# Heads' taps in four groups with two key tiles split by VectorE, and the last layer's weight buffers handed from stage to stage

**Profile.** The page is one execution under the profiler, slowest core; times in us unless marked ns, Lnnn a source line. Parts: engine busy times, 40 slices in busy tenths (PEclk is TensorE's granted clock), DMA queues, the critical chain, the costliest instruction groups (busy, mean ns, idle before and its releaser), DMA issues. The chain is left out here.

```text
span 3554.0 us, 43827 instructions
## 1 busy us (share of the span) xinstructions
PE 3368.8 (95%) x15788; PEld 2677.8 (75%) x15788; DVE 2444.9 (69%) x2047; ACT 1643.0 (46%) x1630; POOL 799.6 (22%) x484
## 2 busy tenths in 40 slices
PE   6999996999999899999799999999999999999998
PEld 4847873888888684797378888878777788888886
DVE  6977777888898698677789888867534333333335
ACT  5234443788888623544378888843323210100001
POOL 0202200111111020220011111115441145535442
PEclk9999998999999999999899999999999999999999
DMA  4110056999999211005699999941102111111111
GB/s 190 40 61 20 8 206 248 390 399 391 399 393 386 99 41 65 18 9 190 256 371 401 391 402 390 395 165 50 42 30 78 36 65 47 57 37 47 59 35 59
DMA packets 126875, 618.90 MB, mean 174 GB/s; under 512 B 17472, under 2 KB 26176, under 8 KB 77632
## 3 DMA queue, kind: packets, MB, share of 16 engines
q1 hardware_dynamic: 116768, 584.95, 42.3%
q0 software_dynamic: 8928, 32.51, 3.4%
q10 hardware_dynamic: 1088, 0.26, 0.0%
HBM read 572.58 MB, written 40.89 MB: 173 GB/s over the span
## 5 line engine op out<-in xcount | busy, mean ns | idle before, releaser
L2140 DVE TENSOR_TENSOR ex_lo<-ex_raw,ex_hi 128x2048 fp32r<-128x2048 f32 x320 | 727.2, 2289 | 115.0 <-ACT ex_hi L2074 112.2
L2074 ACT CAST ex_hi<-ex_raw 128x2048 fp32r<-128x2048 f32 x316 | 604.9, 1915 | 123.4 <-PE psum L1996 117.4
L1994 PE MATMUL psum<-ex_hi,xe_hi 128*128 128x512 f32 x1024 | 403.5, 394 | 1.3 <-DVE xe_lo L2145 1.3
L1995 PE MATMUL psum<-ex_lo,xe_hi 128*128 128x512 f32 x1024 | 400.3, 391 | 0.0
L1996 PE MATMUL psum<-ex_hi,xe_lo 128*128 128x512 f32 x1024 | 400.2, 391 | 0.0
L576 DVE SCALAR_TENSOR_TENSOR mix<-y,lcols,mix 128x1024 f32<-128x1024 f32 x186 | 274.3, 1477 | 6.1
L1994 PEld LDWEIGHTS psum<-ex_hi,xe_hi 128*128 128x128 f32 x1024 | 193.4, 189 | 41.3 <-issue 2.1
L469 PE MATMUL psum<-hn_hi,up_hi 128*128 128x512 f32 x704 | 218.3, 391 | 6.6 <-DVE hn_lo L2242 6.5
L1996 PEld LDWEIGHTS psum<-ex_hi,xe_lo 128*128 128x128 f32 x1024 | 193.3, 189 | 40.5
L1995 PEld LDWEIGHTS psum<-ex_lo,xe_hi 128*128 128x128 f32 x1024 | 193.5, 189 | 39.0
L436 POOL TENSOR_SCALAR up_hi<-first_w 128x1024 fp32r<-128x1024 f32 x42 | 116.6, 2777 | 456.7 <-PE psum L469 456.7
(11 more groups left out here) (478 smaller groups left out, 7363.8 us busy)
## 6 DMA issues: line engine op xcount, KB each, us to landing
ex_raw<-w_experts_dram SPq DMA_DIRECT2D x320, 1024.0 KB, 7.5
first_w<-w_experts_dram SPq DMA_DIRECT2D x64, 1024.0 KB, 8.1
mix<-w_ada_dram SPq DMA_DIRECT2D x64, 512.0 KB, 4.3
first_w<-w_gate_up_dram SPq DMA_DIRECT2D x44, 512.0 KB, 3.2
first_w<-w_in_dram SPq DMA_DIRECT2D x42, 512.0 KB, 3.2
rt_ada<-w_ada_dram SPq DMA_DIRECT2D x32, 512.0 KB, 7.8
wd_raw<-w_down_dram SPq DMA_DIRECT2D x11, 1024.0 KB, 6.6
ada_w<-w_ada_dram SPq DMA_DIRECT2D x8, 1024.0 KB, 18.5
```

Source lines behind the costliest of these rows:

```text
L1994: pe.matmul(bank(out), x_hi, h[:, k, :], start=first, stop=False)
L1995: pe.matmul(bank(out), x_hi, r[:, k, :], start=False, stop=False)
L2074: act.copy(hi[j % PARTS][:], raw[j % RAW][:]).then_inc(w_hi, 1)
L2140: dve.tensor_tensor(lo[j % PARTS][:], raw[j % RAW][:], hi[j % PARTS][:].bitcast(F32), ALU.subtract).then_inc(w_lo, 1)
```

**Timings so far.**

| what | value |
|---|---|
| median of three | 3554.67 us |
| the profiled execution's own time | 3555.84 us |
| its span in the profile | 3554.0 us |
| TensorE (PE) busy | 3368.8 us, 95% |
| VectorE (DVE) busy | 2444.9 us, 69% |
| ScalarE (ACT) busy | 1643.0 us, 46% |
| GpSimd (POOL) busy | 799.6 us, 22% |
| granted TensorE clock, mean | 0.974 of full speed |

**Reference program.**

```python
# first block, twice (DEPTH = 2): attention and convolution mixer, then experts
h = rms_norm(x, norm1_g[l]) * (1.0 + scale1) + shift1
proj = jnp.einsum('bsd,dk->bsk', h, w_in[l])
attn_out = mla_group(c_q, c_kv, k_rope, cos, sin, ...)     # 4 heads, q and k normed per head
conv_out = conv_group(conv_u, conv_w[l], ...)              # 31 taps, 512 channels
mix = jnp.einsum('bsk,kd->bsd', jnp.concatenate([attn_out, conv_out], axis=-1), w_out[l])
x = x + gate1 * mix
x = x + gate2 * expert_choice_ffn(h2, w_router[l], w_gate[l], w_up[l], w_down[l])

# second block, once
proj = jnp.einsum('bsd,de->bse', xn, w_in[l])
o_hg = hgrn2_mix(q, f_logit, i_v, g, lb_all[l], hg_norm_w[l])
o_lru = rglru_mix(lru_x, lru_gate, ...)
h = h + jnp.einsum('bse,ed->bsd', jnp.concatenate([o_hg, o_lru], axis=-1), w_out[l])
hn = rms_norm_2(h, ffn_norm_w[l])
gate, up = jnp.split(jnp.einsum('bsd,df->bsf', hn, w_gate_up[l]), 2, axis=-1)
h = h + jnp.einsum('bsf,fd->bsd', jax.nn.silu(gate) * up, w_down[l])
return rms_norm_2(h, final_norm_w)
```

**Patch.** In `heads` the 24 taps of VectorE are cut 10, 3, 9, 2 instead of 10, 6, 8, with the last two between the second pair of cosines and its rotation. The high parts of the key tiles of two heads go from ScalarE to VectorE, which computes them and their low parts ahead of the low part of the last key tile. In the last layer the buffers of the split weights are one set for all stages. The first output weight tile is split in `mixers`, by ScalarE and VectorE after the sixth block, and the first feed-forward weight tile in `mix_out`, by GpSimd. ScalarE's table is loaded at the end of `mix_out` instead of the start of `feed_forward`.

```diff
-HEADS_TAPS = (10, 6, 8)
+HEADS_TAPS = (10, 3, 9, 2)
...
-        def split_tensors(tag, K, ctx):
+        def split_tensors(tag, K, ctx, parts=None):
...
-                w[part] = [sb(f"{tag}_{part}{b}", [P, K, P], F32R, ctx) for b in range(2)]
+                w[part] = parts[part] if parts else [sb(f"{tag}_{part}{b}", [P, K, P], F32R, ctx) for b in range(2)]
...
 # heads, ScalarE
                         high(turn_order[3])
                         root(1, 1 + len(tiles))
-                        for i in (1, 2):
-                            high(turn_order[i])
...
 # heads, VectorE
                         cosines(1)
+                        taps(HEADS_TAPS[3])
                         rotate(1)
...
                         rope_low(3)
+                        dve.wait_ge(prod, len(tiles))
+                        for n, i in enumerate((1, 2)):
+                            h = turn_order[i]
+                            dve.tensor_scalar(k_hi[:, h, :], k_nope[:, h, :], 1.0, None, ALU.mult).then_inc(hi_after, 1)
+                            dve.wait_ge(hi_after, n + 1)
+                            dve.tensor_tensor(k_lo[:, h, :], k_nope[:, h, :], k_hi[:, h, :].bitcast(F32), ALU.subtract).then_inc(k_split, 1)
                         low(turn_order[3], 2)
...
-                        low(turn_order[1], 3)
-                        low(turn_order[2], 4)
...
 # mix_out
                         for b in range(2):
                             sp.wait_ge(w["split"][b], 2 * (DT // 2) + 1)
-                            sp.dma_start(w["raw"][b][:], tile_of(A["w_gate_up"])(b)).then_inc(next_in, 16)
-                        sp.wait_ge(next_in, 32)
+                            sp.dma_start(w["raw"][b][:], tile_of(A["w_gate_up"])(b)).then_inc(next_in[b], 16)
+                        for b in range(2):
+                            sp.wait_ge(next_in[b], 16)
+
+                    @block.gpsimd
+                    def _(pool):
+                        pool.wait_ge(next_in[0], 16)
+                        pool.wait_ge(w["done"][0], DT // 2 + 1)
+                        pool.tensor_scalar(w["hi"][0][:], w["raw"][0][:], 1.0, None, ALU.mult).then_inc(next_hi, 1)
+                        pool.wait_ge(next_hi, 1)
+                        pool.tensor_tensor(w["lo"][0][:], w["raw"][0][:], w["hi"][0][:].bitcast(F32), ALU.subtract).then_inc(next_lo, 1)
...
-                        for b in range(2):
-                            act.sem_inc(w["split"][b], 1)
-                        first_hi(act, w, 0)
+                        act.sem_inc(w["split"][0], 3)
+                        act.sem_inc(w["split"][1], 1)
...
                             square(n)
+                        act.preload_act_table_set(LOG_EXP)
...
-                        first_lo(dve, w, 0)
...
 # mixers, ScalarE and VectorE, in the loop over blocks t
+                            if t == LT + 1:
+                                act.wait_ge(next_in, 16)
+                                act.copy(parts["hi"][0][:], first_w[:, 0, :, :]).then_inc(next_hi, 1)
...
+                            if t == LT + 1:
+                                dve.wait_ge(next_hi, 1)
+                                dve.tensor_tensor(parts["lo"][0][:], first_w[:, 0, :, :], parts["hi"][0][:].bitcast(F32),
+                                                  ALU.subtract).then_inc(next_lo, 1)
...
 # feed_forward
-                        for b in range(2):
-                            pool.sem_inc(w["split"][b], 1)
+                        pool.sem_inc(w["split"][0], 3)
+                        pool.sem_inc(w["split"][1], 1)
...
-                        act.preload_act_table_set(LOG_EXP)
-                        first_hi(act, w, 0)
...
-                        first_lo(dve, w, 0)
```

More of the change, by code:

```diff
@@ L495, in linear @@
                         pe.wait_ge(inputs, k + 1)
-                        mm = products(pe, 4 * b, w["hi"][b][:, k, :], w["lo"][b][:, k, :], x_hi[:, k, :], x_lo[:, k, :],
-                                      k == 0, k == K - 1)
+                        mm = products(pe, 4 * b, w["hi"][b][:, k, :], w["lo"][b][:, k, :], x_hi(k), x_lo(k), k == 0, k == K - 1)
                     if part:
@@ L752, in lat_spreads @@
                             spread_columns(pe, banks(2), lat_rstd[:, i, :]).then_inc(lat_spread, 1)
-                        linear(pe, h_hi, h_lo, DT, w, 1, h_ready)
+                        linear(pe, lambda k: h_hi[:, k, :], lambda k: h_lo[:, k, :], DT, w, 1, h_ready)
                         for b in range(2):
@@ L793, in heads @@
                          "back", "rows_copied", "spread_done", "q_scaled", "turned", "cos_part", "sin_part", "roped", "k_done", "rope_rounded",
-                         "parts", "hi_rounded", "k_split", "rope_split", "conv_step")
+                         "parts", "hi_rounded", "hi_after", "k_split", "rope_split", "conv_step")
                 (w_in, sq_done, lat_done, summed, prod, raw_done, v_prod, v_copied, row_rooted, root_turned, inverted,
                  back, rows_copied, spread_done, q_scaled, turned, cos_part, sin_part, roped, k_done, rope_rounded,
-                 parts_done, hi_rounded, k_split, rope_split, conv_step) = [sem("hd_" + n) for n in names]
+                 parts_done, hi_rounded, hi_after, k_split, rope_split, conv_step) = [sem("hd_" + n) for n in names]
                 zeroed = sem("hd_zeroed")
@@ L1555, in _, with mix_out @@
                         inverse_norms(act, r, sum_bank, sq_sum)
-        def mix_out(tag, tiles, rows, back):
+        def mix_out(tag, tiles, rows, parts, back):
             with ExitStack() as ctx:
-                w = split_tensors(tag, DT, ctx)
+                w = split_tensors(tag, DT, ctx, parts)
                 mix_hi, mix_lo = (sb(f"{tag}_mix_{n}", [P, DT, S], F32R, ctx) for n in ("hi", "lo"))
                 sq = sb(f"{tag}_sq", [P, 2, S], F32, ctx)
-                hi_done, lo_done, x_back, sq_done, sq_added, next_in = [sem(f"{tag}_{n}") for n in (
-                    "hi_done", "lo_done", "x_back", "sq_done", "sq_added", "next_in")]
+                hi_done, lo_done, x_back, sq_done, sq_added, next_hi, next_lo = [sem(f"{tag}_{n}") for n in (
+                    "hi_done", "lo_done", "x_back", "sq_done", "sq_added", "next_hi", "next_lo")]
+                next_in = [sem(f"{tag}_next_in{b}") for b in range(2)]
                 with nc.Block() as block:
@@ L1601, in _ @@
                             square(n)
+                        act.preload_act_table_set(LOG_EXP)
                     @block.tensor
                     def _(pe):
-                        linear(pe, mix_hi, mix_lo, DT, w, DT // 2, lo_done)
+                        linear(pe, lambda k: mix_hi[:, k, :], lambda k: mix_lo[:, k, :], DT, w, DT // 2, lo_done)
                     @block.vector
@@ L2211, in s2 @@
                 return scols[:, SC[name][0]:SC[name][1]]
[L2213 to L2224, removed]
+            with ExitStack() as outer:
+                parts = {n: [sb(f"w2_{n}{b}", [P, DT, P], F32R, outer) for b in range(2)] for n in ("hi", "lo")}
+                with ExitStack() as ctx:
+                    mix = sb("mix2", [P, DT, S], F32, ctx)
+                    lru = x[:, 0:LT, :]
+                    with ExitStack() as before:
+                        qfg = sb("qfg", [P, 3, HG, S], F32, before)
+                        last = sb("hg_last", [P, HG, NCH], F32, before)
+                        v, xc, kd = x[:, LT:LT + HG, :], mix[:, 0:LT, :], mix[:, LT:LT + HG, :]
+                        project2(mix, qfg, xc, lru, v, kd, last, parts, s2)
+                        mixers(qfg, v, kd, last, parts, s2)
+                    mix_out("so", tile_of(A["w_out_2"]), lambda k: lru[:, k, :] if k < LT else mix[:, k, :], parts,
+                            lambda sp, a, b: sp.dma_start(x[:, a:b, :], x_rows[a * P:b * P, :].rearrange("(k p) s -> p k s", p=P)))
+                feed_forward(s2("ffn_norm"), parts)
             final_norm(out, s2("final"))
@@ L2243, in gain_lo, with project2 @@
                                          op0=ALU.mult, op1=ALU.subtract).then_inc(lo_done, 1)
-        def project2(mix, qfg, xc, lru, v, kd, last, s2):
+        def project2(mix, qfg, xc, lru, v, kd, last, parts, s2):
             q, f, g = (qfg[:, i, :, :] for i in range(3))
@@ L2249, in project2 @@
                 xn_hi, xn_lo = (sb("xn_" + n, [P, DT, S], F32R, ctx) for n in ("hi", "lo"))
-                w = split_tensors("p2", DT, ctx)
+                w = split_tensors("p2", DT, ctx, parts)
                 scale, gain = sq_sum, s2("mix_norm")
@@ L2300, in gate_products @@
                                 mm.then_inc(prod, 1)
-                        linear(pe, xn_hi, xn_lo, DT, w, n_pairs, lo_done,
+                        linear(pe, lambda k: xn_hi[:, k, :], lambda k: xn_lo[:, k, :], DT, w, n_pairs, lo_done,
                                after=[(x_pair + 1 + j, lambda j=j: gate_products(j)) for j in range(LT)])
@@ L2520, in _, with mixers @@
```

(15 more changed lines are left out.)

**Estimate beforehand.** TensorE, busy 95% of the span, bounds the kernel, so only its idle time can pay. Heads 9.6 us, output product 1.1 us and feed-forward start 2.4 us sum to 13 us: 3541.5 us, range 3536 to 3547.

**After the run.** New time over old: 0.9957, so close to no change.

The changed kernel takes 3538.38 us (median of five, 3538.19 to 3540.82), against 3554.67 us before: 16.3 us less, a ratio of 0.9957 with a 95% interval of 0.9947 to 0.9967, or 11.7 to 18.8 us less. The 3554.67 us before are the median of five executions as well. The forecast was 3541.5 us.

A forecast was written before the change was run, and what follows sets the result against it.

The forecast's parts named there:

- the tail of heads: End of heads: filling VectorE's idle 2.70 us with work that closed the stage gains net 1.2 to 1.6 us per layer.
- The reciprocal's term: Heads, both layers: with 3 taps in place of 6, TensorE's 3.48 us wait vanishes; gain 3.5 us per layer.
- least certain part: TensorE's low clock after each pause, which may shorten or shift by one or two us.
- the four moved instructions: End of heads, VectorE: two low parts (2.35 us) and two roundings (0.76 us each), 3.9 us, start in the idle 2.70 us.
- strongest rival: VectorE and GpSimd slow each other in heads' tail, lower clock lasts longer at four stage starts: 3560 us; no separate chance.
- The other half of the rival: Moved pauses leave TensorE at its lower clock for longer at four stage starts, eating the gain; no separate chance.
- The starts of the last two stages: Last layer: output product loses a 1.04 us cast, 1.1 us; feed-forward start loses 1.28 us table load and a cast, 2.4 us.
- The places that receive the moved work: Last layer: the new places of the moved casts and table load are idle, to within some tenths.

**Why the prediction was right.**

The forecast was 3541.5 us, in 3536 to 3547, and the kernel took 3538.38 us, against 3554.67 us before. The direction and the place of the gain were right. The clock behind the wait in heads was left out of the sum, and the tail of heads and the loss in the mixers were mis-sized the other way, so part of the closeness is luck.

**The main cause** of the gain is that VectorE computes the reciprocal of the key norms after 3 taps of its second group in place of 6. Before, six taps stood ahead of it, and TensorE stood still for 3.48 us in each of the first two layers until it came. With the taps cut 10, 3, 9, 2 alone the kernel took 3546.32 us against 3554.69 us, 8.4 us less, and both waits were gone. With two taps moved to the same later place but the reciprocal left behind six taps (10, 6, 6, 2), the kernel took 3554.54 us, and the wait was 3.5 us again in both layers. In both kernels VectorE has the same 24 taps; only how many of them stand ahead of the reciprocal differs.

**The reciprocal's term** was forecast at 2 x 3.5 = 7.0 us and measured 8.4 us; the interval, 5.3 to 11.7 us, can't tell the two apart, but the traces can. The wait also cost TensorE its clock in some places. The forecast named the low clock after pauses as its least certain part and gave it no term. The windows view shows it for the first layer, first before, then after the change (window, us, busy us and number of instructions of TensorE's matmuls, its weight loads, VectorE, ScalarE and GpSimd, then the granted clock as a share of full speed, the DMA share and GB/s); the window starts within 0.5 us of the transposes:

```profile
223.00:228.00 5.00, 4.91 (x14) 2.86 (x15) 4.89 (x5) 1.97 (x3) 0.00 (x0) 0.66 0.00 0
```

```profile
219.00:224.00 5.00, 5.00 (x19) 2.60 (x18) 4.89 (x5) 3.52 (x6) 0.00 (x0) 1.00 0.00 0
```

After the wait, part of the 5 us ran at the lower of the two levels, 1.2 GHz in place of 2.4 GHz: 14 matmuls in 4.91 us busy against 19 in 5.00 us. The transposes and the six value products behind them took from 223.09 to 228.29, 5.20 us, and after the change from 219.41 to 223.00, 3.59 us: 1.6 us more of gain in this layer. A fall of the clock doesn't follow each time. Three kernels keep the wait (the one before, the one with the taps cut 10, 6, 6, 2, and the one with only the last layer's edits), each in two layers: in four of these six places the six value products took 4.1 to 4.4 us, in two of them 2.88 us. In the four kernels without the wait (the whole change, heads alone, the taps alone, and the whole change with a split of the last layer one block later) they took 2.88 us in all eight places. By these counts the clock adds 4/6 x 2 x 1.6 = 2.1 us to the 7.0 us of the waits, an estimate of 9.1 us beside the 8.4 us measured. The Trainium skill, "TensorE: Matmul & The Clock Gate", section "What's actually happening", has the same two levels, and says that the activity monitor runs freely and that where the clock changes therefore depends on where the first matmul lands in its window. The traces agree in that the place varies: the same 3.5 us wait was followed by the lower clock four times out of six. That the monitor's phase is the reason was not tested.

**The tail of heads** was forecast at 1.2 to 1.6 us per layer. In the traces TensorE's pause between heads and attention fell from 3.80 to 2.76 us, 1.04 us per layer, a little less than forecast. By the medians the kernel with all of heads changed (3543.17 us) is 3.1 us below the one with the taps alone, which is within the noise. The forecast let the four moved instructions push the rest back by 1.2 us; the first low part behind them began 4.04 us after VectorE's work before them had ended, where the one behind the wait had begun after 2.70 us, so the push was 1.34 us. The second rounding took 0.89 us where the first took 0.69 us, and the second low part 1.30 us where the first took 1.23 us, both while GpSimd was at work on the queries. That fits half of the forecast's strongest rival, that VectorE and GpSimd slow each other there, but no run separates it. The last low part took 1.74 us, which is not new, as the one behind the wait already took 1.72 us before the change. The other half of the rival, a lower clock for longer at the stage starts, went both ways in single profiles: at the start of the second layer's attention the granted clock was 0.73 before and 0.58 after over 6 us, at that of the output product 0.66 before and 0.83 after over 10 us.

**The starts of the last two stages** were forecast at 1.1 and 2.4 us. The pauses of TensorE fell by 1.14 us (6.04 to 4.90) and 2.31 us (6.48 to 4.17), so both terms were right as far as the starts go.

**The places that receive the moved work** were called idle "to within some tenths", and this is the step that failed. The split of the first output weight tile cost 0.98 us in the mixers: the step from one block to the next took 7.82 us in place of 6.84 us. VectorE and ScalarE had the room; GpSimd, whose share the forecast didn't ask about, was staging the next block, and one of its steps took 1.60 us in place of 0.62 us beside VectorE's subtraction, so the score products that need it came 0.98 us later. With the split moved one block on, where GpSimd has nothing to do, the kernel took 3538.77 us, the step was 6.85 us again and the split cost nothing. "SBUF — State Buffer" in the Trainium skill, section "SBUF: two separate sides", says that VectorE with two inputs in SBUF and a GpSimd operation that reads SBUF take turns at one pair of ports, each for its whole instruction. The trace agrees: GpSimd's step, which began 0.16 us after VectorE's subtraction, ended 0.48 us after it. The last layer's edits alone took 3551.82 us against 3554.69 us, 2.9 us less (interval of the ratio 0.9983 to 1.0001), near the 1.14 + 2.31 - 0.98 = 2.5 us of the traces, where the forecast had 1.1 + 2.4 = 3.5 us.

**The sum.** The waits that the traces show add up to 2 x 3.48 + 2 x 1.04 + 2.5 = 11.5 us, and with the estimate of 2.1 us for the clock in heads to 13.6 us. The time fell by 16.3 us, with an interval of 11.7 to 18.8 us, so neither this sum nor the 13 us of the forecast is told apart from it. The two profiled spans differ by 17.3 us. Of that, heads gives 6.3 us in the first layer and 4.7 us in the second, the last layer's edits give 2.5 us, and the other 3.8 us lie in stretches whose work the change leaves alone. Up to 1.6 us of these can be chance: from the first matmul of the output product to that of feed-forward the changed kernel took 92.80 us, while the kernel with only the last layer's edits took 94.36 us and the changed one with the split in the mixers one block later 93.32 us, with the same code and pauses there. The first 10 us or so of that stretch ran at a granted clock of 0.83, 0.68 and 0.79.

TensorE's busy and idle times don't settle more. The kernel with the taps cut 10, 6, 6, 2 is as slow as the one before, and its profile has TensorE busy for 3364.1 us and idle for 187.3 us, against 3368.8 and 185.2 us in the one before. The changed kernel with the split one block later is as fast as the change itself (3538.77 us), and has 3365.0 and 172.8 us against 3360.5 and 176.2 us. So the two samples of each speed differ by 2 to 5 us in either figure. The forecast of 13 us lies below the result because it left out the clock in heads, while the loss of 0.98 us in the mixers, also left out, and a tail put 0.5 us too high worked the other way; the rest of the 3.1 us between forecast and result is not told apart from noise.

**What to carry to other kernels.**

When an engine fills its spare time with independent work between steps that others wait for, what matters is how much of the filler stands ahead of the step that the busiest engine needs next, and not how much there is in all. Look for the filler that ends just when that engine's wait ends, and move it behind. Before work is moved into the idle time of VectorE, look at what GpSimd does in the same microseconds, since a place that was free on VectorE alone cost 0.98 us here.

**What the runs showed of the hardware.**

- A wait of 3.5 us in a stretch of dense matmuls was followed by a lower granted clock in part of the next 5 us (0.66 of full speed over them) four times out of six; without the wait the six products behind it ran at the same speed in all eight places. The lower clock cost 1.6 us in the first layer of the kernel before.
- The same code after the same pause of 4.90 us ran its first 10 us at a granted clock of 0.83 in one execution and 0.68 in another. TensorE's busy time for the same 15788 matmuls was 3368.8 us in the profile before and 3364.1 us in that of a kernel whose time doesn't differ from it, so a difference of this size between two single profiles can be chance.
- A VectorE subtraction of 128x1024 stretched a GpSimd step of 128x256 from 0.62 to 1.60 us, while it was itself hardly held up (1.28 us after 1.23 us).
